# Feed-forward of a streaming encoder: token sums from the residual, gated products behind evictions, two down groups at the end

## The diff under test

The token sums are no longer added up from high and low parts of ub: ScalarE scales x by the gain once more into whole (unsplit) pieces, ahead of the reciprocal root, and VectorE forms T1 to T4 from those. The low parts of the sums move from GpSimd to VectorE. On ScalarE the high parts of strip weights and token sums change places. In a product stage the two gated products come behind the add for the last product; where a down group follows, they come behind its first two evictions. The last three product stages of a layer are followed by both last down groups; the last two activated blocks have tiles of their own for that.

```diff
 STRIPS = FIRST_FF + 2 * PLAIN
 
 
-STAGES = [("M", 2), ("D", 0)] + [st for n in range(1, NG - 1) for st in (("M", 2 * n + 1), ("M", 2 * n + 2), ("D", n))] \
-    + [("M", FF - 1), ("D", NG - 1)]
+STAGES = [("M", 2), ("D", 0)] + [st for n in range(1, NG - 2) for st in (("M", 2 * n + 1), ("M", 2 * n + 2), ("D", n))] \
+    + [("M", FF - 3), ("M", FF - 2), ("M", FF - 1), ("D", NG - 2), ("D", NG - 1)]
 assert [i for kind, i in STAGES if kind == "M"] == list(range(PLAIN, FF))
 N_ENTRIES, N_UNITS = {"M": 7, "D": 4}, {"M": 7, "D": 8}
 ENTRY0 = [sum(N_ENTRIES[kind] for kind, _ in STAGES[:n]) for n in range(len(STAGES) + 1)]
...
 assert ENTRY0[-1] % 4 == 0
 E_A11, E_A12, E_S2, E_S1, E_A22, E_S3, E_S4 = range(7)
 U_P1, U_P2, U_P6, U_P5, U_P4, U_P7, U_P3 = range(1, 8)
-T1, T2, T3, T4 = range(4)
+T1, T4, T3, T2 = range(4)
 T_ORDER = (T2, T1, T4, T3)
 PSRCH = NSRCH - 1
 
...
         a1_hi = place("a1_hi", B12_O + 4096, [P, TOK], F32R)
         a1_lo = place("a1_lo", B12_O + 4096 + TILE, [P, TOK], F32R)
         w_ada = place("w_ada", B12_O + 4096 + 2 * TILE, [P, D], F32)
-        assert B12_O + 8192 + 2 * TILE <= RING_O
+        act_kept = place("act_kept", B12_O + 4096 + 2 * TILE, [P, 2, SHIFT], F32)
+        assert B12_O + 4096 + 3 * TILE <= RING_O
         mix = place("mix", H_O, [P, KD, TOK], F32)
         W_O = H_O + KD * TILE
         vaug = place("vaug", W_O, [P, QB + 1, 2, P], F32)
...
         ada_later = [place(f"ada_later{s}", X_O + s * 4096, [P, D], F32) for s in range(ADA_SLOTS)]
         ada_junk = place("ada_junk", X_O + ADA_SLOTS * 4096, [P, D], F32)
         tb = place("tb", R_O, [P, 8, 4, HALF], F32R)
-        tf = place("tf", R_O + 4 * BLOCK, [P, 4, 4, HALF], F32)
-        f11 = place("f11", R_O + 3 * BLOCK, [P, 4, HALF], F32)
+        tw = place("tw", R_O + 3 * BLOCK, [P, 5, 4, HALF], F32)
+        f11, tf = tw[:, 0], tw[:, 1:5]
         Q_O = R_O + 8 * BLOCK
         rstd2 = place("rstd2", Q_O, [P, 2, HALF], F32)
         gate_f = place("gate_f", Q_O + 8 * HALF, [P, 2, HALF], F32)
...
         A0_O = at[0]
         a0_hi = place("a0_hi", A0_O, [P, TOK], F32R)
         a0_lo = place("a0_lo", A0_O + TILE, [P, TOK], F32R)
-        a_hi, a_lo = [a0_hi, a1_hi], [a0_lo, a1_lo]
+        at_end = [place(f"at_end{n}", R_O + n * TILE, [P, TOK], F32R) for n in range(4)]
+
+        def a_hi(f):
+            return at_end[f % 2] if f >= FF - 2 else (a0_hi, a1_hi)[f % 2]
+
+        def a_lo(f):
+            return at_end[2 + f % 2] if f >= FF - 2 else (a0_lo, a1_lo)[f % 2]
+
+        def acted_in(f):
+            return act_kept if f == FF - 2 else up_f
         smax2 = small("smax2", [P, 2, 2, 8], F32)
         smax_s = small("smax_s", [P, 2, N_SL + 1], F32)
         ada_gate = [place(f"ada_gate{s}", at[0] + s * 4 * D, [P, D], F32) for s in range(2)]
...
+        def ub_whole(kk):
+
+            return tw[:, 0:2, kk] if kk < 4 else tw[:, 2:5:2, kk - 4]
...
                     for e in range(2):
                         split_lo(n * 2 + (FIRST_OUT + 2 + e), e)
 
-                def turned_lo(part):
-                    for n, t in enumerate(T_ORDER):
-                        pool.wait_ge(t_hi_ready.sem, t_hi_ready.at(l, 4 * part + n + 1))
-                        rows = slice(2 * part, 2 * part + 2)
-                        nc.gpsimd.tensor_tensor(tb[:, 4 + t, rows, :], tf[:, t, rows, :], tb[:, t, rows, :].bitcast(F32),
-                                                ALU.subtract).then_inc(t_ready.sem, 1)
-
                 def entry_lo(sn, e):
 
                     n = ENTRY0[sn] + e
...
                         pool.wait_ge(w_used.sem, w_used.at(l, FIRST_FF + 3 + n // 2))
 
                 split_lo(FIRST_FF + 2, 0)
-                turned_lo(0)
                 split_lo(FIRST_FF + 3, 1)
-                turned_lo(1)
                 for sn, (kind, i) in enumerate(STAGES):
                     if kind == "D":
                         for e in range(4):
...
                                                     scale=gain[:, 1, d, c:c + 1])
                     last.then_inc(h_hi_ready.sem, 1)
                 nc.scalar.preload_act_table_set(LN_EXP)
+
+                def whole(part):
+
+                    for kk, dst in [(kk, dst) for j in range(2 * part, 2 * part + 2)
+                                    for kk, dst in ((j, ub_whole(j)), (4 + j, ub_whole(4 + j)))]:
+                        for c, (t0, t1, w) in enumerate(((0, SEQ, HP_), (SEQ, TOK, HS))):
+                            at = HP_ * c
+                            last = nc.scalar.activation(dst[:, :, at:at + w], halves(x[:, kk, t0:t1]), ACT.Copy,
+                                                        scale=gain[:, 1, kk, c:c + 1])
+                    last.then_inc(whole_ready.sem, 1)
+
+                act.wait_ge(w_used.sem, w_used.at(l, FIRST_FF))
+                whole(0)
+                whole(1)
                 act.wait_ge(rms_summed.sem, rms_summed.at(l, 2))
                 nc.scalar.activation(rstd2[:, :, HP_:SHIFT], halves(ps[:, 5, 0:DEC]), ACT.Ln, bias=eps[:, 0:1], scale=1.0 / D)
                 nc.scalar.activation(rstd2[:, :, 0:HP_], ps[:, 3:5, :], ACT.Ln, bias=eps[:, 0:1], scale=1.0 / D)
...
                 def acted_hi(f):
 
                     act.wait_ge(act_ready.sem, act_ready.at(l, 2 * f + 2))
-                    nc.scalar.copy(halves(a_hi[f % 2][:, 0:SEQ]), up_f[:, :, 0:HP_])
-                    nc.scalar.copy(halves(a_hi[f % 2][:, SEQ:TOK]), up_f[:, :, HP_:SHIFT]).then_inc(a_hi_ready.sem, 1)
+                    nc.scalar.copy(halves(a_hi(f)[:, 0:SEQ]), acted_in(f)[:, :, 0:HP_])
+                    nc.scalar.copy(halves(a_hi(f)[:, SEQ:TOK]), acted_in(f)[:, :, HP_:SHIFT]).then_inc(a_hi_ready.sem, 1)
 
                 def entry_hi(sn, e):
 
...
                         act.wait_ge(raw_loaded[which].sem, raw_loaded[which].at(l, (sn + 1) * DMA))
                     nc.scalar.copy(e_hi[n % 4][:], src).then_inc(e_hi_ready.sem, 1)
 
+                split_hi(l, FIRST_FF + 2, 0)
                 turned_hi(0)
-                split_hi(l, FIRST_FF + 2, 0)
                 silu(0, 0)
                 silu(0, 1)
+                turned_hi(1)
                 split_hi(l, FIRST_FF + 3, 1)
-                turned_hi(1)
                 acted_hi(0)
                 silu(1, 0)
                 silu(1, 1)
...
                                 entry_hi(sn + 1, e)
                         silu(i, 1)
                         if i == FF - 1:
+                            acted_hi(i - 1)
                             acted_hi(i)
+                    elif i == NG - 2:
+                        for e in range(4):
+                            entry_hi(sn + 1, e)
                     elif i < NG - 1:
                         for e in (E_A11, E_A12, E_S2):
                             entry_hi(sn + 1, e)
...
                                                         skip_group_check=True)
                     last.then_inc(ff_done.sem, 1)
 
-                def fed(sn, d, rows):
-
-                    for at, f in enumerate(rows):
+                def fed(sn, i, d):
+
+                    for f in range(2):
                         n = ENTRY0[sn] + d // 2
-                        for p, (wt, mv) in enumerate(((e_hi, a_hi), (e_hi, a_lo), (e_lo, a_hi))):
+                        hi, lo = a_hi(2 * i + f), a_lo(2 * i + f)
+                        for p, (wt, mv) in enumerate(((e_hi, hi), (e_hi, lo), (e_lo, hi))):
                             for t in range(NT):
                                 last = nc.tensor.matmul(ps[:, 3 * (d % 2) + t, 0:TW], wt[n % 4][:, 2 * (d % 2) + f, :],
-                                                        mv[f][:, t * TW:t * TW + TW],
+                                                        mv[:, t * TW:t * TW + TW],
                                                         start=(f == 0 and p == 0), stop=(f == 1 and p == 2))
-                    if rows[-1] == 1:
-                        last.then_inc(ff_done.sem, 1)
+                    last.then_inc(ff_done.sem, 1)
 
                 for sn, (kind, i) in enumerate(STAGES):
                     if kind == "M":
...
                         pe.wait_ge(a_taken.sem, a_taken.at(l, 2 * m + 1))
                         product(sn, E_S4, ub[:, 2], ub[:, 5], (6, 7), True, True)
                         continue
-                    pe.wait_ge(up_taken.sem, up_taken.at(l, STAGES[sn - 1][1] + 1))
+                    if STAGES[sn - 1][0] == "M":
+                        pe.wait_ge(up_taken.sem, up_taken.at(l, STAGES[sn - 1][1] + 1))
+                    pe.wait_ge(a_ready.sem, a_ready.at(l, 2 * i + 2))
                     for d in range(KD):
                         if d % 2 == 0:
                             pe.wait_ge(e_ready.sem, e_ready.at(l, ENTRY0[sn] + d // 2 + 1))
-                        if d >= 2:
+                        if d >= 2 or i == NG - 1:
                             pe.wait_ge(x_fed.sem, x_fed.at(l, KD * i + d - 1))
-                        if d == 0 and i == NG - 1:
```

(60 more changed lines are left out.)

## What the kernel has to compute

```python
D_MODEL = 1024
DEPTH = 2
D_FF = -(-(8 * D_MODEL) // (3 * 256)) * 256      # 2816 = 22 blocks of 128
...
    x = x + ga1 * mix
    h2 = rmsnorm(x, g_norm2[l]) * (1.0 + sc2) + sh2
    x = x + ga2 * ((jax.nn.silu(h2 @ w_gate[l]) * (h2 @ w_up[l])) @ w_down[l])
```

## The kernel as it stood

| what | us |
|---|---|
| median of 3 runs | 3011.46 (3011.06 to 3020.69) |
| the profiled execution | 3013.64 |
| its span in the trace | 3011.6 |
| TensorE matmul busy | 2782.9 (92%) |
| TensorE weight load busy | 2371.9 (79%) |
| VectorE busy | 2107.1 (70%) |
| ScalarE busy | 1136.2 (38%) |
| GpSimd busy | 1032.2 (34%) |

### Its profile

How to read it: one execution, slowest core, us unless ns; L and a number is a source line. 1 busy time by engine, 2 the same in 40 slices (tenths; PEclk the granted TensorE clock), 3 DMA queues, 4 the chain that set the end, 5 groups by cost and what they waited for, 6 DMA issues and landing times.

```text
span 3011.6 us, 44427 instructions
## 1 busy us (share of the span) xinstructions
PE 2782.9 (92%) x17291; PEld 2371.9 (79%) x17326; DVE 2107.1 (70%) x3502; ACT 1136.2 (38%) x1714; POOL 1032.2 (34%) x640
## 2 busy tenths in 40 slices
PE   5999889999899999999889989899999999999996
PEld 2779733379899999999876976334989999999995
DVE  7758677776877777776675766768686666666666
ACT  4246646533322222232233565563332222222222
POOL 1411410011745555554242134000145544444441
PEclk9999989999999999999999999999999999999998
DMA  5412100242211112111151310003311111111111
GB/s 218 135 66 85 37 22 1 63 161 79 64 57 57 57 58 77 57 50 57 36 177 50 122 48 29 1 1 126 138 53 50 43 43 57 48 51 43 43 43 72
DMA packets 78549, 201.09 MB, mean 67 GB/s; under 512 B 16144, under 2 KB 38928, under 8 KB 77200
## 3 DMA queue, kind: packets, MB, share of 16 engines
q1 hardware_dynamic: 77296, 194.19, 19.0%
q10 hardware_dynamic: 1056, 4.19, 0.3%
HBM read 186.28 MB, written 11.54 MB: 66 GB/s over the span
## 4 chain that ended last, share of the span: by engine, by line
PE 57%; DVE 22%; ACT 9%; DVEq 6%; issue 3%; POOL 1%; DMA 1%; ACTq 0%; SPq 0%; POOLq 0%
PE ps L1574 22%; PE ps L1585 12%; PE ps L1177 11%; ACT notsel L902 5%; PE ps L1435 3%; DVE up_f L2156 3%; DVE x L2097 2%; PE ps L1419 2%; DVE up_f L2171 2%; DVEq L2223 2%; DVE smax L2002 1%; DVE hf L1668 1%; PE ps L1228 1%; DVE ada_later L1687 1%; DVEq L2227 1%
## 5 line engine op out<-in xcount | busy, mean ns | idle before, releaser
L2097 DVE SCALAR_TENSOR_TENSOR x<-ps,mod,x 128x704 f32<-128x704 f32 (+2 forms) x576 | 298.9, 578 | 224.2 <-PE ps L1585 179.4
L1574 PE MATMUL ps<-tb,e_hi 128*128 128x266 f32 x2560 | 421.4, 287 | 2.6 <-POOL e_lo L768 2.5
L685 POOL TENSOR_TENSOR w_lo<-w_raw,w_hi 128x1024 fp32r<-128x1024 f32 x58 | 144.5, 2491 | 761.3 <-ACT w_hi L853 761.3
L1574 PEld LDWEIGHTS ps<-tb,e_hi 128*128 128x128 f32 x2560 | 358.3, 189 | 4.9 <-issue 3.1
L902 ACT ACTIVATE notsel<-score,s_cand 128x384 bf16<-128x384 f32 (+3 forms) x248 | 297.8, 1203 | 141.7 <-DVE s_cand L1798 141.5
L768 POOL TENSOR_TENSOR e_lo<-e_sum,e_hi 128x512 fp32r<-128x512 f32 x160 | 243.9, 1535 | 285.9 <-DVE e_sum L2207 143.0
L1574 PE MATMUL ps<-ub,e_hi 128*128 128x266 f32 x1920 | 318.4, 288 | 13.7 <-DVE gate_f L2226 11.1
L1585 PE MATMUL ps<-a_hi,e_hi 128*128 128x352 f32 x1056 | 234.4, 331 | 55.2 <-DVE x L2097 44.6
L1574 PEld LDWEIGHTS ps<-ub,e_hi 128*128 128x128 f32 x1920 | 270.9, 189 | 17.9 <-DVE gate_f L2226 14.9
L1574 PE MATMUL ps<-tb,e_lo 128*128 128x266 f32 x1280 | 262.6, 287 | 0.0
L768 POOL TENSOR_TENSOR e_lo<-w_raw,e_hi 128x512 fp32r<-128x512 f32 x124 | 158.2, 1287 | 264.0 <-ACT e_hi L1096 264.0
(11 more groups left out here) (311 smaller groups left out, 5704.1 us busy)
## 6 DMA issues: line engine op xcount, KB each, us to landing
ada_later<-in_w_ada SPq DMA_DIRECT2D x48, 512.0 KB, 3.6
w_raw<-in_w_up SPq DMA_DIRECT2D x48, 512.0 KB, 3.5
raw_b<-in_w_up SPq DMA_DIRECT2D x40, 512.0 KB, 4.3
w_raw<-in_w_in SPq DMA_DIRECT2D x34, 512.0 KB, 3.6
cw<-in_convw SPq DMA_DIRECT2D x32, 512.0 KB, 4.6
w_raw<-in_w_down SPq DMA_DIRECT2D x22, 512.0 KB, 3.9
raw_b<-in_w_down SPq DMA_DIRECT2D x22, 512.0 KB, 4.7
w_raw<-in_w_out SPq DMA_DIRECT2D x16, 512.0 KB, 3.5
```

The costliest lines, as they stand in the source:

```text
L685: nc.gpsimd.tensor_tensor(w_lo[slot][:], w_raw[:], w_hi[slot][:].bitcast(F32), ALU.subtract)\
L1574: last = nc.tensor.matmul(ps[:, bank, 0:HT], wt[n % 4][:, j, :], mv[:, j, t * HT:t * HT + HT], start=(first and j == 0 and p == 0), stop=( ...
L2097: last = nc.vector.scalar_tensor_tensor(out=dst, in0=src, scalar=mod[:, which, d, c:c + 1], in1=dst, op0=ALU.mult, op1=ALU.add)
```

## On the chip

The edit saved 3.0% of the run time.

The changed kernel takes 2923.03 us (median of 4 runs, 2922.84 to 2929.52) against 3015.35 us before (4 runs, 3011.06 to 3020.69): a ratio of 0.9698, 95% interval 0.9674 to 0.9722. By the ratio that is about 91 us less (by the medians 92); 66 us less had been forecast, and 2923 us lies under the forecast range.

The account below looks back on a forecast made before the run. TensorE was taken to set the pace, so its standing time counts: 31 + 11 + 16 + 4 = 62 us, plus some 4 us, gives 66 us less, to 2945 us, between 2930 and 2963.

Parts of the forecast that it names:

- the late first eviction stops TensorE in each down group: Down groups: the third block waits for the first eviction, which VectorE begins late because both gated products stand ahead of it.
- The size of it, 31 us: Down groups: of the 44.6 us wait on x, about 13 us stays with the last groups and about 31 us goes.
- the stops between two product stages go, 11 us: Product stage behind another: first gated half stands ahead of the sum freeing banks 6 and 7; 11.1 us in 18 pieces goes.
- other late pieces and slow restarts: Beyond the main terms: some 4 us more gained where other late pieces and slow restarts fade.
- the forecast's two terms: Feed-forward pairs: 31 us from the wait on x and 11 us from the sum that frees banks 6 and 7.
- The end of a layer: Last group: a whole down group covers the wait for the last low part and slow matmuls; 8 us per layer, 16 us.
- The start, 4 us: Layer start: the 10.2 us wait for w_lo goes, a later reciprocal root takes time back; 4 us gained.
- the 7.4 us of the forecast: Layer start: eight scaled products ahead of the reciprocal root make TensorE wait, giving back about 3.7 us per layer.

## Looking back

### Why the prediction was right in its direction and too small

The main cause of the 91 us is the new place of the two gated products in VectorE's order. With that alone the kernel took 2951.75 us against 3016.86 us, a ratio of 0.9776 (0.9753 to 0.9798), and the feed-forward stretches of the trace were 62.7 us shorter, of 90.9 us with the whole change. A pair of product stages with its down group went from 67.6 to 69.4 us down to 64.84 us in the second layer, where TensorE did not stop in it, and to 65.13 us in most of the first.

- That the late first eviction stops TensorE in each down group, and that the gated products ahead of it make it late: right, but the second product alone does it. VectorE had stood 0.99 us for silu on ScalarE and then taken 0.90 us for that product. With only that product moved behind the first eviction, a kernel of 2976.95 us, the stop of about 2.06 us in each of 20 down groups shrank to at most 0.37 us.
- The size of it, 31 us: wrong, and this is the step that failed most. It was got by taking 13 us off the booked 44.6 us for the last groups, which stay; they turned out to hold 8.8 us. And the booked idle time is not the cost of a stop: from one row of matmuls to the next, 2.06 us are lost where at most 1.9 us are booked. 20 stops of 2.06 us are 41 us.
- That the stops between two product stages go, 11 us: right, but again 0.77 us each where 0.6 us is booked, 14 us for 18.
- The forecast gave about 4 us in all to other late pieces and slow restarts. In the kernel before, 4 of the 20 stops in down groups were followed by matmuls at half pace (rows of three every 0.88 us instead of 0.48 us, granted clock 0.65 over 3 us), 1.53 us each, 6.1 us. 41 + 14 + 6 = 61 us, against 42 us in the forecast's two terms and some of its 4 us, and 62.7 us measured. In the changed kernel's second layer all eight pairs show a granted clock of 1.00.
- The end of a layer, where placing both down groups behind the last product stages was to give 16 us: right to within about 2 us. The whole change took 20.9 us off the two ends, the new order alone 6.0 us, which leaves 15 us; with only the end changed, a kernel of 3006.03 us, the ends were 10.6 us shorter.
- The start, 4 us: too small. With only the start changed (token sums from scaled pieces, their low parts on VectorE, the exchanged copies on ScalarE) it was 10.4 us (3007.72 us, ratio 0.9964, 0.995 to 0.9979). That the later reciprocal root gives time back was sized well: TensorE waits 8.2 us for it instead of 2.1 us, 6.1 us against the 7.4 us of the forecast. The forecast stopped at the plain strips, which in the second layer went from 58.7 to 56.4 us. The first product stage behind them gained more: from the end of the strips to the third block of the first down group 31.9 us became 26.7 us, of which 2.1 us is the stop. Before, that stage waited for low parts of weights that GpSimd could only begin when it was through with the sums; such waits of product stages were 5.1 us before, 4.7 us with the new order alone, and 0.6 us with the start alone or with the whole change. The forecast's sum had no term for them.
- What the parts make together: on top of the new order's 62.7 us the whole change gained 10.8 us at the start, 15 us at the end and 2.4 us in the pairs. In the traces of the parts tried alone the three make only 62.7 + 6.0 + 6.4 = 75 us: start alone and end alone lengthened the stops between product stages from 11.1 to 23.6 and 20.4 us, and under the new order those stops do not exist. The measured ratios show no such shortfall: 0.0224 + 0.0036 + 0.0045 is as much as the 0.0302 of the whole. So a loss from trying the parts alone is seen in one profiled execution of each kernel, and not shown in the measured times.

### What to carry to other kernels

When a stop of TensorE is costed from a table of waits, measure it once from the start of one row of matmuls to the start of the next, and count the slow rows behind it: here 35.8 booked microseconds of waits were about 47. On the engine that frees the buffers, let the instruction that frees go first and put work that waits for a third engine behind it. And a part tried alone can look smaller than it is because another stop grows: with the start alone, the trace has the start 10.4 us shorter and the pairs behind it 4.6 us longer; look at which wait grew before dropping a part.

### What the runs showed of the hardware

A stop of some 2 us in a down group was followed by matmuls at half pace in 4 of 20 cases of the kernel before (granted clock 0.65 over 3 us, behind stretches at 1.00) and not in the other 16; in the kernel with the start alone it was 2 of 20. So a short stop sometimes costs three quarters as much again, 1.53 us behind 2.06 us. What decides it is open.

VectorE's instructions with two inputs in SBUF and GpSimd's held each other up. VectorE's differences of token sums in the kernel before took 1.27 us each alone and 3.3 to 3.4 us beside GpSimd's low parts, four of which took GpSimd 13.87 us (timeline of the kernel before, second layer, VectorE then GpSimd):

```profile
2222.56 1.27 DVE L2142 TENSOR_TENSOR tf<-tf 128x1064 f32<-128x1064 f32 x1
...
2236.02 3.39 DVE L2142 TENSOR_TENSOR tf<-tf 128x1064 f32<-128x1064 f32 x1
...
2234.78 13.87 POOL L755 TENSOR_TENSOR tb<-tf,tb 128x1064 fp32r<-128x1064 f32 x4
```

With the low parts on VectorE, four of them took it 4.8 us, and GpSimd was free. The Trainium skill says on its page "SBUF — State Buffer", section "Who interferes with whom", that a VectorE instruction with two SBUF inputs contends with a GpSimd instruction that reads SBUF. The traces agree, with 3.39 us against 1.27 us here and 1.94 or 2.77 us against 0.90 us at the stops between product stages. The same page of the Trainium skill says, in its section "Summary: rules for kernel authors", that the one that is issued second is then blocked until the first has finished. The changed kernel's trace agrees: a difference that began at 2189.28 us, 0.27 us behind a GpSimd instruction of 2.39 us, took 3.25 us and so ended 1.13 us behind that instruction, and the next one, with GpSimd still, took 1.27 us.
